# A layer with product-key experts on 8 cores: which expert weights are converted when, and when they are stored

## What was changed

In the front six pairs are converted at once behind the weights (two before) and the other 36 are spread over the later tiles; 42 pairs are converted there in all. 22 pairs are cast on the way into SBUF in passes one and two: 11 sparse ones (13 to 41, about every 3.5th pair, and 6 and 10) and 11 dense ones (every second pair from 43). The sparse ones are stored in the second pass, as before. The dense ones are not: in the third pass eight of them are converted from DRAM to DRAM, one every five pairs from pair 131 on, V two pairs behind U, and three (43, 51, 59) are cast once more and stored. Two copies of the sample's key and value cache move from windows 5 and 7 to windows 12 and 13, and the gates' exponents of three more tiles are taken by ScalarE and not by GpSimd.

```diff
-DIRECT = (6, 10, 14, 18, 22, 26, 30, 34, 38, 42, 44, 46, 48, 50, 52, 54, 56, 58, 60, 62)
-CAST = DIRECT + tuple(PAIRS + q for q in DIRECT)
+SPARSE = (6, 10, 13, 17, 20, 24, 27, 31, 34, 38, 41)
+DENSE = tuple(range(43, PAIRS, 2))
+THIRD = (43, 51, 59)
+DIRECT = SPARSE + DENSE
+CONVERT = {3 + 5 * k + 2 * PAIRS: q for k, q in enumerate(q for q in DENSE if q not in THIRD)}
+CAST = DIRECT + tuple(PAIRS + q for q in DIRECT) + tuple(2 * PAIRS + q for q in THIRD)
+KEPT = tuple(PAIRS + q for q in SPARSE) + tuple(2 * PAIRS + q for q in THIRD)
 SCRATCHED = [q for q in range(PAIRS) if q not in DIRECT]
 GROUPS = 4
+EARLY = 6
...
 def kept(q):
-    return PAIRS <= q and q in CAST
+    return q in KEPT
...
             def load_u(q):
-                if q < PAIRS:
-                    g = q * GROUPS // PAIRS
-                    sp.wait_ge(s[f"UTs_cast{g}"], 16 * scratched_in(g))
+                g = q % PAIRS * GROUPS // PAIRS
+                if q < PAIRS or converted(q):
+                    sp.wait_ge(s[f"UTs_cast{g}"], 16 * converted_in(g, q))
...
-                if k == 17 and w == 5:
+                if k == 17 and w == 12:
                     sp.dma_start(out=nk_s[:, 0:127, :], in_=ck[:, 1:128, :]).then_inc(s["ks_st"], 16)
-                if k == 17 and w == 7:
+                if k == 17 and w == 13:
                     sp.dma_start(out=nv_s[:, 0:127, :], in_=cv[:, 1:128, :]).then_inc(s["ks_st"], 16)
...
-                for q in SCRATCHED[(i - 1) * len(SCRATCHED) // NT:i * len(SCRATCHED) // NT]:
-                    convert(q)
+                rest = len(SCRATCHED) - EARLY
+                for q in SCRATCHED[EARLY + (i - 2) * rest // (NT - 1) if i > 1 else 0:EARLY + (i - 1) * rest // (NT - 1)]:
+                    convert_u(q)
+                    convert_v(q)
...
-            for q in CAST:
-                cast_u(q)
-                cast_v(q)
-            for p in range(POS[9], len(ORDER)):
+            for q in range(NRP, 3 * PAIRS):
+                if q in CAST:
+                    cast_u(q)
+                    cast_v(q)
+                if q in CONVERT:
+                    pool.wait_ge(s["act_ps"], 2 * (q - NRP) + 2)
+                    convert_u(CONVERT[q])
+                if q - 2 in CONVERT:
+                    pool.wait_ge(s["act_ps"], 2 * (q - NRP) + 2)
+                    convert_v(CONVERT[q - 2])
+            for p in range(POS[12], len(ORDER)):
                 power(p)
...
-                    if n - first_step(w) == 26 and w < 6:
+                    if n - first_step(w) == 26 and w < 9:
                         gate_exponents(POS[w + 3])
```

More of the change, by code:

```diff
@@ L159, in scratched_in, with converted, converted_in @@
     return len([q for q in SCRATCHED if q * GROUPS // PAIRS == g])
+def converted(q):
+    return q % PAIRS in [x for at, x in CONVERT.items() if at // PAIRS == q // PAIRS]
+def converted_in(g, q):
+    return scratched_in(g) + len([x for at, x in CONVERT.items() if at // PAIRS <= q // PAIRS and x * GROUPS // PAIRS == g])
 def casts(q):
@@ L167, in keeps @@
 def keeps(q):
-    return len([x for x in CAST if PAIRS <= x <= q and x % NRP == q % NRP])
+    return len([x for x in KEPT if x <= q and x % NRP == q % NRP])
 def kept(q):
-    return PAIRS <= q and q in CAST
+    return q in KEPT
 def arrived(s, matrix, q):
@@ L440, in load_v @@
             def load_v(q):
-                if q < PAIRS:
-                    g = q * GROUPS // PAIRS
-                    sp.wait_ge(s[f"Vs_cast{g}"], 16 * scratched_in(g))
+                g = q % PAIRS * GROUPS // PAIRS
+                if q < PAIRS or converted(q):
+                    sp.wait_ge(s[f"Vs_cast{g}"], 16 * converted_in(g, q))
                 if kept(q - NRP):
@@ L453, in keep_u @@
                 sp.wait_ge(*arrived(s, "U", q))
-                sp.dma_start(out=UTs[q - PAIRS, :, 0:2048], in_=UTb[q % NRP][:, :, :].rearrange("p c x -> p (c x)")).then_inc(s[f"U_keep{q % NRP}"], 16)
+                sp.dma_start(out=UTs[q % PAIRS, :, 0:2048], in_=UTb[q % NRP][:, :, :].rearrange("p c x -> p (c x)")).then_inc(s[f"U_keep{q % NRP}"], 16)
             def keep_v(q):
                 sp.wait_ge(*arrived(s, "V", q))
-                sp.dma_start(out=Vs[q - PAIRS, :, 0:2048], in_=Vb[q % NRP][:, :, :].rearrange("p c x -> p (c x)")).then_inc(s[f"V_keep{q % NRP}"], 16)
+                sp.dma_start(out=Vs[q % PAIRS, :, 0:2048], in_=Vb[q % NRP][:, :, :].rearrange("p c x -> p (c x)")).then_inc(s[f"V_keep{q % NRP}"], 16)
             def load_h(m):
@@ L583, in power, with convert_u, convert_v @@
                 pool.tensor_tensor(out=Ge[0:n, :], in0=etile[0:n, :], in1=Gd[0:n, :], op=ALU.pow).then_inc(s["Ge"], 1)
[L585 to L588, removed]
+            def convert_u(q):
+                pool.dma_start(out=UTs[q, :, 0:2048], in_=UT_d[q]).then_inc(s[f"UTs_cast{q * GROUPS // PAIRS}"], 16)
+            def convert_v(q):
+                pool.dma_start(out=Vs[q, :, 0:2048], in_=V_d[q]).then_inc(s[f"Vs_cast{q * GROUPS // PAIRS}"], 16)
             def cast_u(q):
```

## The computation

```python
def peer_tokens(xn, w_query, sub_keys, expert_u, expert_v):
    n = xn.shape[0]
    q = (xn @ w_query).reshape(n, PEER_HEADS, 2, HALF_KEY).astype(jnp.float32)
    s = jnp.einsum('nhpc,hpkc->nhpk', q, sub_keys.astype(jnp.float32))
    s_top, i_top = lax.top_k(s, TOPK)
    ...
    expert = i1 * N_KEYS + i2
    g = jax.nn.softmax(best, axis=-1)
    act = jax.nn.gelu(jnp.einsum('nhkd,nd->nhk', expert_u[expert], xn).astype(jnp.float32), approximate=False)
    return jnp.einsum('nhk,nhkd->nd', (g * act).astype(xn.dtype), expert_v[expert])
...
        h_p = h_p + merge_heads(attn, gm, out_norm_w[layer], w_out[layer])
        h_p = h_p + peer(rms_norm(h_p, norm_ffn_w[layer]), w_query[layer], sub_keys[layer], expert_u[layer], expert_v[layer])
```

## Where the time went without the edit

| what | value |
|---|---|
| median of 3 runs | 2803.39 us |
| the profiled execution's own time | 2799.23 us |
| its span on the slowest core (core 6) | 2797.4 us |
| spans of the eight cores | 2770.8 to 2797.4 us |
| mean granted TensorE clock, core 6 | 0.943 |
| PE busy | 2446.5 us (87%) |
| DVE / ACT / POOL busy | 1597.7 / 960.7 / 330.4 us |
| moved by DMA | 569.15 MB |
| queue q1 (SyncE's), share of 16 engines | 52.4% |
| queue q0 (GpSimd's), share of 16 engines | 25.0% |

### Profiler output for the unedited kernel

One profiled execution on the slowest core, in us unless ns is written; L12 is line 12 of the kernel. 1 busy time (PEld: TensorE's weight loads), 2 busy tenths in 40 slices (PEclk: granted clock), 3 DMA queues, 4 the chain that ended last, 5 costly groups with the idle time before them and its releaser, 6 DMA issues.

```text
span 2797.4 us, 50296 instructions; the slowest of 8 cores (2770.8 to 2797.4 us)
## 1 busy us (share of the span) xinstructions
PE 2446.5 (87%) x14938; PEld 1324.4 (47%) x15208; DVE 1597.7 (57%) x4820; ACT 960.7 (34%) x1979; POOL 330.4 (12%) x201
## 2 busy tenths in 40 slices
PE   3676666774788999999799999999999999999998
PEld 1333333332355555554455555555555555555543
DVE  3566888874567657574556657675575733421111
ACT  2555555562333333232223223232332323321111
POOL 1030333200000100000002020220202200000000
PEclk8688888897899999999899999999999999999999
DMA  9599999998798989999986766666666665556678
GB/s 179 92 141 155 147 162 162 152 152 137 203 257 238 223 204 255 245 248 232 236 239 211 225 205 219 203 217 205 209 214 200 217 205 200 196 204 221 216 233 281
DMA packets 191361, 569.15 MB, mean 203 GB/s; under 512 B 46336, under 2 KB 51616, under 8 KB 190160
## 3 DMA queue, kind: packets, MB, share of 16 engines
q1 hardware_dynamic: 154800, 451.44, 52.4%
q0 software_dynamic: 30224, 98.58, 25.0%
q10 hardware_dynamic: 6080, 15.91, 3.0%
HBM read 605.19 MB, written 107.45 MB: 255 GB/s over the span
## 4 chain that ended last, share of the span: by engine, by line
PE 67%; DMA 14%; DVE 9%; issue 6%; ACT 2%; SPq 1%; DVEq 0%; ACTq 0%; POOL 0%; POOLq 0%
PE p_T L875 28%; PE p_O L903 10%; PE p_M L903 9%; PE p_T L903 5%; DMA s_UTb<-UTs 4%; PE p_F L903 4%; PE p_F L828 3%; PE p_O L712 3%; DMA Ss<-s_Sst 3%; DMA s_UTb<-UT 2%; DMA UTs<-s_UTb 2%; DMA s_win_b<-win 1%; PE p_F L645 1%; SPq L450 1%; DMA XTs<-s_XTo 1%
## 5 line engine op out<-in xcount | busy, mean ns | idle before, releaser
L875 PE MATMUL p_T<-s_XTr,s_UTb 128*128 128x384 bf16 (+3 forms) x6144 | 1029.1, 311 | 49.1 <-DMA s_UTb<-UTs 36.1
L1165 ACT ACTIVATE s_HT<-p_T 128x384 bf16<-128x384 f32 (+3 forms) x768 | 350.8, 457 | 1457.2 <-PE p_T L875 1457.1
L875 PEld LDWEIGHTS p_T<-s_XTr,s_UTb 128*128 128x128 bf16 x6144 | 583.2, 98 | 484.5 <-issue 81.0
L1585 DVE TENSOR_TENSOR s_HT<-s_HT,s_WT 128x128 bf16<-128x128 bf16 (+2 forms) x1024 | 274.5, 289 | 742.9 <-ACT s_HT L1165 742.2
L903 PE MATMUL p_O<-s_Vb,s_HT 128*128 128x512 bf16 x1446 | 442.5, 383 | 19.8 <-DVE s_HT L1585 6.8
L903 PE MATMUL p_M<-s_Vb,s_HT 128*128 128x512 bf16 x1214 | 394.1, 381 | 5.6 <-DVE s_hb L1550 1.9
L583 POOL TENSOR_TENSOR s_Ge<-s_iotaf,s_Gd 128x128 f32<-128x128 f32 (+1 forms) x11 | 228.6, 20786 | 779.1 <-DVE s_Gd L1500 779.1
L1082 ACT CAST s_WT<-p_F 128x512 bf16<-128x512 f32 x512 | 295.8, 581 | 14.7 <-PE p_F L828 14.5
L903 PE MATMUL p_T<-s_Vb,s_HT 128*128 128x512 bf16 x638 | 242.3, 380 | 4.5 <-ACT s_HT L1165 1.6
L828 PE MATMUL p_F<-s_Ab,s_Bb 128*128 128x128 bf16 x2064 | 200.0, 221 | 42.4 <-ACT s_WT L1082 34.1
L903 PE MATMUL p_F<-s_Vb,s_HT 128*128 128x512 bf16 x570 | 217.9, 382 | 2.5 <-DVE s_hb L1550 2.5
(11 more groups left out here) (192 smaller groups left out, 2037.4 us busy)
## 6 DMA issues: line engine op xcount, KB each, us to landing
s_UTb<-UTs SPq DMA_DIRECT2D x344, 512.0 KB, 5.7
s_Vb<-Vs SPq DMA_DIRECT2D x344, 512.0 KB, 4.7
UTs<-UT POOLq DMA_DIRECT2D x44, 512.0 KB, 179.4
Vs<-Vv POOLq DMA_DIRECT2D x44, 512.0 KB, 184.9
s_UTb<-UT POOLq DMA_DIRECT2D x40, 512.0 KB, 8.8
s_Vb<-Vv POOLq DMA_DIRECT2D x40, 512.0 KB, 9.1
Ss<-s_Sst SPq DMA_DIRECT2D x32, 512.0 KB, 17.2
s_Sall<-Ss SPq DMA_DIRECT2D x52, 256.0 KB, 6.0
```

The source lines that it names most:

```text
L875: mm = pe.matmul(A[:, c0:c1], lhsT=UTb[q % NRP][:, n % 2, dc * 128:(dc + 1) * 128], rhs=XTr[:, dc, base + c0:base + c1], start=(dc == 0), ...
L1165: act.activation(out=HT[n % 3][:, c0:c1], in_=A[:, c0:c1], func=AF.Gelu).then_inc(s["gelu"], 1)
L1585: last = v.tensor_tensor(out=hv, in0=hv, in1=WT[:, s0:s1, n % NCH, :], op=ALU.mult)
```

## Forecast, written ahead of the run

The prediction took DMA to bound two stretches where the change acts, the front's end and the second pass's dense part, and TensorE the rest. 30 + 27 - 5 - 6 - 3 = 43 us off gave 2760 us, 8 in 10 within 2730 to 2788.

## On the chip

Faster: a run takes 0.71% less time than it did.

The kernel after takes 2786.95 us (median of 18 runs) against 2801.89 us (median of 18) for the kernel before; the ratio is 0.9929 with a 95% interval of 0.9912 to 0.9946. That is 20 us, or 0.7%, faster, where 43 us were forecast.

The account below looks back on a forecast made before the run.

Parts of the forecast that it names:

- The idle DMA time around 100 us: Front: four more pairs go into nearly idle DMA between 93 and 150 us; counted as 30 us off.
- The waits of 55 us: Front's end: the chain waits 55 us for two small stores behind the conversions; alone they would need perhaps 15.
- Two pairs fewer in the front: Front: two pairs leave it and four more fill the hole, so the backlog ends some 45 us sooner.
- Without stores and without a cache copy: Second pass, dense part: the store that a buffer's next load awaits and one cache copy go; 27 us off.
- Two more casts in the first pass: First pass, where DMA is full: two added casts cost 5 us.
- The sum: Whole kernel: 30 + 27 - 5 - 6 - 3 = 43 us off.
- Eight conversions in the third pass: Third pass, DMA share 0.71 brought near 1.0: no buffer waits for them, but loads land later; cost 6 us.
- Three exponents on ScalarE and three castings with stores: Exponents moved to ScalarE and three castings with stores: together cost 3 us.

## Looking back

### Why the kernel got faster by half of what was forecast

The main causes of the gain: the stores of the dense pairs left the second pass, and four more of the front's conversions were put into a hole in its DMA near 100 us. The dense stretch of the second pass became 28.9 us shorter and the front 19.9 us (means of the eight cores). The main cause of its being only 20 us in all: the two additional cast pairs, 22 instead of 20, which need two more casts in the first pass and two more casts and stores in the second. With nine sparse pairs instead of eleven, and so 44 conversions in the front instead of 42, the mean span of the cores was 17.4 us lower than that of the kernel after on the same chip; that kernel was timed at 0.9857 of the kernel before (0.979 to 0.9924), against 0.9923 for the kernel after. The forecast of 0.985 did not miss by those pairs alone: it also had the front's gain too large and the third pass's loss too small.

Beyond the early conversions the gains and the losses cancel: 28.9 us gained in the dense part and 30.9 us lost elsewhere. With the six early conversions alone the mean span fell by 20.0 us, and with the whole change by 20.2 us on the same chip.

Point by point, as the prediction had it:

- The idle DMA time around 100 us takes the early conversions, and the stores at the front's end stop waiting behind a backlog; 30 us off. The mechanism was right: the two stores of 20.31 and 34.87 us left the chain, and with the early six alone the front ended at 685.2 us, like the kernel after at 685.8. The size was too large: 19.9 us in the mean of the cores. The waits of 55 us were read on the slowest core, where the first step began at 719 us, while the mean of the eight was 705.7. The 30 us were an allowance: 55 us less 15 for the stores alone, which in fact land in 2.9 us at the median on core 6 now, and something off since TensorE and not DMA sets the time once the backlog is gone. The gain also depends on the trace: on the chip of the experiments the front fell from 711.6 to 685.2 us, 26 us. After the change the eight cores begin their steps within 9 us of each other instead of 22.
- Two pairs fewer in the front shorten it too: the step counted six pairs of 8 us as 45 us less backlog. It failed. Four pairs moved into the hole were enough; after that the DMA engines are mostly idle from 620 to 680 us on core 6. With 44 pairs converted the front took 685.2 us in one kernel and 687.1 us in another, with 42 it took 684.2 to 685.8 us.
- Without stores and without a cache copy the dense part of the second pass gives 27 us back. Right: 28.9 us. With the copies moved alone the stretch was 4.5 us shorter than before, and 7.0 us shorter than in another kernel with the same work there on the same chip, so by difference the stores are 22 to 24 of it. The chain before had a store of 19.37 us and a load of 18.63 us behind it there, and the chain after has none. No run takes the stores out alone.
- Two more casts in the first pass cost 5 us. Mis-sized by half: 10.4 us between before and after, 10.1 us between eleven and nine pairs on one chip.
- The sum had no term for the two more casts and stores in the second pass's sparse part, though the rows showed a DMA share of 0.94 there. This is the missing step: 7.5 us more than before, 7.1 us between eleven and nine. Part of it is where the pairs stand: in the kernel after five stored pairs are followed three pairs later by a cast into the same buffer, and with the same eleven pairs placed so that none is, the sparse part took 247.2 us against 251.1 on the same chip, and the mean span over runs was 6.1 us lower. Another 3 us of that part go only with the number of pairs: with nine it took 244.0 us.
- Eight conversions in the third pass cost 6 us. The direction was right, the size 10 to 12 us: steps 256 to 340 took 246.7 us with them (248.1 on the chip of the experiments) and 236.5 without. As forecast no load waits for a buffer that a conversion holds; the loads of weights beside them land 1.1 us later at the median for U and 1.3 us for V, and TensorE was idle for DMA for 7.2 us in that pass, against 0.0 without them.
- Three exponents on ScalarE and three castings with stores cost 3 us. Right: 2.7 us are left in the third pass without the conversions.

The means add up: 19.9 and 28.9 us gained, 10.4, 7.5 and 13.0 us lost, 17.9 us net, against 17.8 us in the mean span. Against the forecast, the front gave 10 us less, the casts in the first two passes cost 13 us more, the third pass 4 us more, and the dense part gave 2 us more: 25 us in all.

Why does a cast pair cost the first pass 5 us? In engine time a pair cast instead of loaded is 3.2 us more: GpSimd's queue took 37.3% of the engines from 690 to 1260 us for 65 casts in the kernel after, 3.3 us each; SyncE's queue moved 94.13 MB in 52.0%, 1.7 us for a tile of 0.52 MB. The traces show what TensorE lost. Between eleven and nine pairs it was idle for DMA for 4.8 us more in the first pass, and its granted clock there was 0.949 against 0.964, which is up to 5.3 us more. After a wait of 2.98 us the clock stood mostly at 1.2 GHz and eight matmuls took 2.71 us, where they take 1.30 at 2.4 GHz. So about half of the price is the wait and half the lower clock around it. The forecast's 5 us for both pairs is less than even their engine time, 6.5 us. The same holds for the gain: in the dense part of the second pass the idle time for DMA fell from 20.1 to 3.1 us and the granted clock rose from 0.922 to 0.988, which is up to 10.7 us (means of the eight cores).

### What to carry to other kernels

Work that leaves a full stretch of DMA has to land in an empty one. Four conversions did, in the 37 idle microseconds near the start. The stores of the second pass were replaced by conversions in the third, where the DMA share was 0.71, and these took 10 to 12 us of the gain back. Two more cast pairs went from a front that had just become slack into two stretches that were full, and gave back 17 us. So when two changes relieve the same bottleneck, price the second one against the profile that the first one leaves, here at most 2.4 us and not 16. Count a moved transfer in every pass in which it recurs. Price it by what TensorE loses, the wait and the lower clock after it, and not by the transfer alone. Read a wait that is to go on all cores, since the slowest core's value, 55 us here, can overstate it. And compare small differences on one chip: across chips the placement of the sparse pairs seemed to be worth nothing, and on one chip it was worth 6 us.

### What the runs showed of the hardware

A conversion from DRAM to DRAM landed in 114 to 119 us at the median over the whole kernel, most of them in the front, and in 7.0 to 7.5 us in the third pass: in the front many are queued at once on engines that are full, so the long time tells nothing of a conversion's price. Changing ScalarE from Gelu to Exp and back in the chain of steps costs two table loads of 1.28 us, of which some 0.8 us reached the end: in the trace the first load runs while TensorE is still at its matmuls, and Gelu comes 1.28 us late by the second. After an idle time of 2.98 us TensorE's granted clock read 0.57 over 3 us, and then 1.00 again.
